# Two weight units meet each incoming tile of x; row halves, squares and factors in a new order at the start

## The edit

The first half of unit 1 is loaded behind tile 1 of x, and the second halves of units 0 and 1 behind tiles 3 and 4, so that both units lie ahead of tile 5. TensorE multiplies each tile of x with unit 0 and with unit 1 before it goes on. The totals and the spreading of the factors move from between the half-row products to places behind the second channel tile of the fifth and of the sixth. The chunks of the rows are rounded (ScalarE) and cut (VectorE) in the order `ROWS_AT`: row sum 0 and row sum 5 come among the tiles of x. The additions of squares stand earlier, and the rounding of the first weight pieces stands behind the copy of the factors.

```diff
-ROW_LO_VECTOR = tuple(range(STRASSEN))
-ROW_ORDER = (0, 1, 2, 3, 4, 5, 6)
-
-TWO_ROWS = [m for m in range(STRASSEN) if len(ROW_SUMS[m]) > 1]
+
+ROWS_AT = ((0, 0), (5, 0), (0, 1), (5, 1), (2, 0), (2, 1), (1, 0), (1, 1), (3, 0), (3, 1), (4, 0), (4, 1), (6, 0), (6, 1))
+
+TWO_ROWS = [m for m, chunk in ROWS_AT if len(ROW_SUMS[m]) > 1 and chunk == 0]
...
         def row_lo_wait(engine, m, chunk):
 
-            mine = [n for n in range(STRASSEN) if (n in ROW_LO_VECTOR) == (m in ROW_LO_VECTOR)]
-            engine.wait_ge(s_lo_dve if m in ROW_LO_VECTOR else s_lo_pool, 2 * mine.index(m) + chunk + 1)
+            engine.wait_ge(s_lo_done, ROWS_AT.index((m, chunk)) + 1)
...
-            load_rows(0)
-            sp.dma_start(w_raw[:, 0, 0:PIECE], a["weights"][0][:, 0:PIECE]).then_inc(first_loaded, 16)
-            load_rows(1)
-            sp.dma_start(w_raw[:, 0, PIECE:UNIT], a["weights"][0][:, PIECE:UNIT]).then_inc(w_loaded[0], 16)
-            for k in range(2, KT):
+            for k in range(KT):
                 load_rows(k)
-            for f in range(1, F_UNITS):
+                if k < 2:
+                    sp.dma_start(w_raw[:, k, 0:PIECE], a["weights"][k][:, 0:PIECE]).then_inc(first_loaded[k], 16)
+                elif 3 <= k < 5:
+                    sp.dma_start(w_raw[:, k - 3, PIECE:UNIT],
+                                 a["weights"][k - 3][:, PIECE:UNIT]).then_inc(w_loaded[k - 3], 16)
+            for f in range(2, F_UNITS):
                 if f >= F_RAW:
                     unit_used(*f_units[f - F_RAW])
                 sp.dma_start(w_raw[:, f % F_RAW, :], a["weights"][f]).then_inc(w_loaded[f % F_RAW], 16)
...
             def up_direct(n):
 
                 s, half = DIRECT[n]
-                if n == 4:
-                    row_totals()
-                elif n == 5:
-                    spread_factors()
-                elif n == 6:
+                if n == 6:
                     pe.wait_ge(rstd_done, 1)
                 if half == 0:
                     f_raw_wait(pe, s)
                 for k in range(KT):
+                    if (n, k) == (4, 2):
+                        row_totals()
+                    elif (n, k) == (5, 2):
+                        spread_factors()
                     mm = nc.tensor.matmul(bank(n)[:, 0:HN], w_raw[:, s, k * P:(k + 1) * P],
                                           gained[:, k, half * HN:(half + 1) * HN], start=k == 0, stop=k == KT - 1)
                 mm.then_inc(direct_done, 1)
 
             def up_first():
 
-                pe.wait_ge(first_loaded, 16)
+                def meet(s, k):
+                    if k == 0:
+                        pe.wait_ge(first_loaded[s], 16)
+                    elif k == KT // 2:
+                        f_raw_wait(pe, s)
+                    for half in range(2):
+                        mm = nc.tensor.matmul(bank(2 * s + half)[:, 0:HN], w_raw[:, s, k * P:(k + 1) * P],
+                                              gained[:, k, half * HN:(half + 1) * HN], start=k == 0, stop=k == KT - 1)
+                    return mm
+
+
                 for k in range(KT):
-                    if k == KT // 2:
-                        f_raw_wait(pe, 0)
                     pe.wait_ge(gained_done[k // (KT // 2)], k % (KT // 2) + 1)
-                    for half in range(2):
-                        mm = nc.tensor.matmul(bank(half)[:, 0:HN], w_raw[:, 0, k * P:(k + 1) * P],
-                                              gained[:, k, half * HN:(half + 1) * HN], start=k == 0, stop=k == KT - 1)
+                    mm = meet(0, k)
+                    if k == KT - 1:
+                        mm.then_inc(direct_done, 2)
+                    if k == 1:
+                        meet(1, 0)
+                    if k >= 1:
+                        mm = meet(1, k)
                 mm.then_inc(direct_done, 2)
...
             up_first()
-            for n in range(2, len(DIRECT)):
+            for n in range(4, len(DIRECT)):
                 up_direct(n)
...
-            def round_rows_1(m):
-                for chunk in range(2):
+            rows_rounded = [0]
+
+            def round_rows_1(count):
+                for m, chunk in ROWS_AT[rows_rounded[0]:rows_rounded[0] + count]:
                     if m in TWO_ROWS:
                         act.wait_ge(row_sum_done, 2 * TWO_ROWS.index(m) + chunk + 1)
                     else:
                         act.wait_ge(gained_done[ROW_SUMS[m][0][0]], 2 * chunk + 2)
                     copy(s_hi[:, m, 2 * chunk:2 * chunk + 2, :], whole_rows(m, chunk), s_hi_done)
+                rows_rounded[0] += count
 
             first_squares(0)
-            round_rows_1(0)
+            round_rows_1(4)
             first_squares(1)
             first_squares(2)
             act.dma_start(params[:, KT:N_PAR], a["params"][:, KT:N_PAR]).then_inc(params_loaded, 16)
             first_squares(3)
-            round_rows_1(1)
-            round_rows_1(2)
-            round_rows_1(3)
+            round_rows_1(4)
             row_deviation()
             load_table(ACT.Silu)
-            round_pieces(4)
-            round_rows_1(4)
+            round_rows_1(2)
             act.wait_ge(rstd_spread, 1)
             copy(rstd1[:], ps[:, 6 * BANK:6 * BANK + LOC], rstd_done)
+            round_pieces(4)
+            round_rows_1(2)
 
             def memory_squares():
                 act.wait_ge(mem_loaded, 16)
@@ -1298,7 +1301,7 @@
 
             gate_silu(0, 1)
             round_pieces(F_CUT)
-            round_rows_1(5)
+            round_rows_1(2)
             gate_silu(0, 0)
             act.dma_start(mem_tok[:], a["mem_in"]).then_inc(mem_loaded, 16)
...
                     if i < FIRSTS:
                         begin_results(g, i)
-                    if (g, i) == (1, 1):
-                        round_rows_1(6)
...
-            def sum_rows(m):
+            def sum_rows(m, chunks=range(2)):
 
                 first, op, second = ROW_SUMS[m]
                 i = TWO_ROWS.index(m)
                 if i >= 3:
 
                     row_lo_wait(dve, TWO_ROWS[i - 3], 1)
-                for c in range(2):
+                for c in chunks:
...
 
-            def own_row_lo(m):
-                for chunk in range(2):
-                    cut_rows(nc.vector, dve, m, chunk, s_lo_dve)
+            rows_cut = [0]
+
+            def own_row_lo(count):
+                for m, chunk in ROWS_AT[rows_cut[0]:rows_cut[0] + count]:
+                    rows_cut[0] += 1
+                    dve.wait_ge(s_hi_done, rows_cut[0])
+                    s = slice(2 * chunk, 2 * chunk + 2)
+                    cut(s_lo[:, m, s, :], whole_rows(m, chunk), s_hi[:, m, s, :], s_lo_done)
...
             dve.wait_ge(gain_loaded, 16)
-            for k in range(5):
-                gain_rows(k)
-            own_row_lo(0)
+            gain_rows(0)
+            gain_rows(1)
+            sum_rows(5, range(1))
+            own_row_lo(1)
+            gain_rows(2)
+            own_row_lo(1)
+            gain_rows(3)
+            sum_rows(5, range(1, 2))
+            gain_rows(4)
+            own_row_lo(1)
+            add_first_squares(1)
             gain_rows(5)
-            add_first_squares(1)
+            own_row_lo(1)
             gain_rows(6)
+            add_first_squares(2)
             gain_rows(7)
-            add_first_squares(2)
             sum_rows(1)
-            sum_rows(3)
             add_first_squares(3)
             end_first_squares()
-            own_row_lo(1)
+            own_row_lo(2)
+            sum_rows(3)
+            first_factors()
             own_row_lo(2)
             make_sums(2)
-            first_factors()
             sum_rows(4)
-            own_row_lo(3)
+            own_row_lo(2)
             dve.wait_ge(rstd_done, 1)
             for n in range(4):
                 take_direct(n)
-            own_row_lo(4)
+            own_row_lo(2)
             make_sums(6)
-            sum_rows(5)
             take_direct(4)
             take_direct(5)
             sum_rows(6)
-            own_row_lo(5)
             take_direct(6)
             take_direct(7)
             hidden_product(0, 1)
@@ -1805,7 +1817,7 @@
                     if i // 2 in ADDED:
                         add_results(g, i)
                     if (g, i) == (1, 1):
-                        own_row_lo(6)
+                        own_row_lo(2)
```

More of the change, by code:

```diff
@@ L429, in program @@
         x_loaded = [sem(f"x_loaded{k}") for k in range(KT)]
-        first_loaded = sem("first_loaded")
+        first_loaded = [sem("first_loaded0"), sem("first_loaded1")]
         f_sum_done, f_hi_done, f_lo_done, f_used = sem("f_sum_done"), sem("f_hi_done"), sem("f_lo_done"), sem("f_used")
@@ L435, in program @@
         gate_scaled, value_scaled = sem("gate_scaled"), sem("value_scaled")
-        row_sum_done, s_hi_done, s_lo_pool, s_lo_dve = (
-            sem("row_sum_done"), sem("s_hi_done"), sem("s_lo_pool"), sem("s_lo_dve"))
```

(4 more changed lines are left out.)

## The computation

```python
def rms_norm(x, g):
    xf = x.astype(jnp.float32)
    y = xf * lax.rsqrt(jnp.mean(xf * xf, axis=-1, keepdims=True) + EPS)
    return (y * g.astype(jnp.float32)).astype(x.dtype)

def swiglu_ffn(h, w_up, w_down):
    a, b = jnp.split(h @ w_up, 2, axis=-1)
    return (jax.nn.silu(a) * b) @ w_down
...
        x = x + 0.5 * swiglu_ffn(rms_norm(x, ffn1_norm[l]), ffn1_w_up[l], ffn1_w_down[l])
```

## Where the time went without the edit

| | |
|---|---|
| time, median of 3 runs | 761.48 us (761.17 to 761.58) |
| the profiled execution | 762.09 us; span of its slowest core 760.3 us |
| spans of the cores | 757.9 to 760.3 us |
| TensorE (PE) busy | 748.5 us, 98% |
| VectorE (DVE) busy | 637.1 us, 84% |
| ScalarE (ACT) busy | 403.2 us, 53% |
| GpSimd (POOL) busy | 306.2 us, 40% |
| share of PE in the chain that ended last | 91% |
| DMA x to SBUF, 8 tiles | 320 KB each, 9.1 us from issue to landing |

### One profiled run, no edit

One profiled execution on the slowest core, in us unless ns is written; L12 is line 12 of the kernel. 1 busy time (PEld: TensorE's weight loads), 2 busy tenths in 40 slices (PEclk: granted clock), 3 DMA queues, 4 the chain that ended last, 5 costly groups with the idle time before them and its releaser, 6 DMA issues.

```text
span 760.3 us, 11868 instructions; the slowest of 8 cores (757.9 to 760.3 us)
## 1 busy us (share of the span) xinstructions
PE 748.5 (98%) x4414; PEld 680.6 (90%) x4414; DVE 637.1 (84%) x885; ACT 403.2 (53%) x639; POOL 306.2 (40%) x212
## 2 busy tenths in 40 slices
PE   7999999999999999999999999999999999999996
PEld 5789999999999999999999998989887777678885
DVE  3889989998989898989797788799668778799996
ACT  3644464444343434353535355552267777688885
POOL 0348886868686868685968600000000000000000
PEclk9999999999999999999999999999999999999999
DMA  8347140404030403131312376694229998899992
GB/s 248 117 141 229 47 158 10 156 12 141 27 139 28 140 28 124 44 112 56 110 58 92 104 220 226 217 287 156 61 71 302 333 299 285 293 319 316 321 317 93
DMA packets 41697, 122.29 MB, mean 161 GB/s; under 512 B 3880, under 2 KB 4008, under 8 KB 41384
## 3 DMA queue, kind: packets, MB, share of 16 engines
q1 hardware_dynamic: 38304, 111.95, 45.6%
q10 hardware_dynamic: 3336, 9.59, 4.3%
HBM read 121.00 MB, written 3.15 MB: 163 GB/s over the span
## 4 chain that ended last, share of the span: by engine, by line
PE 91%; DVE 4%; DMA 2%; issue 2%; ACT 1%; SPq 0%; DVEq 0%; ACTq 0%
PE ps L670 26%; PE ps L672 26%; PE ps L671 26%; PE ps L726 3%; PE ps L857 2%; PE ps L929 1%; DMA x<-x_in 1%; PE ps L1010 1%; DVE w_lo L505 1%; DMA w_raw<-weights 1%; PE ps L1095 1%; ACT w_hi L1165 1%; PE ps L987 1%; PE ps L1043 0%; PE ps L1120 0%
## 5 line engine op out<-in xcount | busy, mean ns | idle before, releaser
L670 PE MATMUL ps<-s_hi,f_hi 128*128 128x320 f32 x560 | 173.2, 309 | 0.0
L672 PE MATMUL ps<-s_hi,f_lo 128*128 128x320 f32 x560 | 172.9, 309 | 0.0
L671 PE MATMUL ps<-s_lo,f_hi 128*128 128x320 f32 x560 | 172.9, 309 | 0.0
L569 POOL TENSOR_TENSOR f_lo<-w_raw,f_hi 128x512 fp32r<-128x512 f32 x84 | 122.5, 1472 | 22.1 <-ACT f_hi L1174 22.0
L670 PE MATMUL ps<-hid_hi,f_hi 128*128 128x320 f32 x352 | 109.5, 311 | 0.6 <-DVE x L1760 0.3
L672 PE MATMUL ps<-hid_hi,f_lo 128*128 128x320 f32 x352 | 108.7, 309 | 0.0
L671 PE MATMUL ps<-hid_lo,f_hi 128*128 128x320 f32 x352 | 108.7, 309 | 0.0
L670 PEld LDWEIGHTS ps<-s_hi,f_hi 128*128 128x128 f32 x560 | 105.1, 188 | 0.1
L671 PEld LDWEIGHTS ps<-s_lo,f_hi 128*128 128x128 f32 x560 | 105.1, 188 | 0.1
L672 PEld LDWEIGHTS ps<-s_hi,f_lo 128*128 128x128 f32 x560 | 105.1, 188 | 0.0
L505 DVE TENSOR_TENSOR w_lo<-w_raw,w_hi 128x1024 fp32r<-128x1024 f32 x75 | 90.5, 1221 | 7.3 <-ACT w_hi L1165 5.9
(11 more groups left out here) (232 smaller groups left out, 1476.1 us busy)
## 6 DMA issues: line engine op xcount, KB each, us to landing
w_raw<-weights SPq DMA_DIRECT2D x153, 512.0 KB, 6.9
w_wide<-weights SPq DMA_DIRECT2D x54, 512.0 KB, 10.2
x<-x_in SPq DMA_DIRECT2D x8, 320.0 KB, 9.1
bias_rows<-rel_ext ACTq DMA_DIRECT2D x1, 2560.0 KB
bias<-bias_rows ACTq DMA_DIRECT2D x8, 320.0 KB, 7.1
gates<-b_gate ACTq DMA_DIRECT2D x1, 1536.0 KB, 10.9
mem_tok<-mem_in ACTq DMA_DIRECT2D x1, 1024.0 KB, 7.5
w_raw<-weights SPq DMA_DIRECT2D x2, 256.0 KB, 5.3
```

Of the source, the lines that this page charges most:

```text
L569: nc.gpsimd.tensor_tensor(f_lo[:, f_slot(p), :], whole_piece(p)[0], f_hi[:, f_slot(p), :].bitcast(F32), ALU.subtract).then_inc(f_lo_done, 1)
L670: nc.tensor.matmul(dst, sh, mh, start=start, stop=False)
L671: nc.tensor.matmul(dst, sh, ml, start=False, stop=False)
L672: return nc.tensor.matmul(dst, sl, mh, start=False, stop=stop)
```

## A guess before measuring

The prediction took TensorE to bound the kernel from the first product on. Filling 4.05 us of waits, less a 0.5 us gap, gave 3.5 us less: 761.5 - 3.5 = 758.0 us, range 756.9 to 760.0 us.

## On the chip

The edit hardly moved the run time (-0.36%).

The changed kernel took 758.7 us (median of five executions, 758.4 to 759.4 us) against 761.65 us before: ratio 0.9964, 95% interval 0.9953 to 0.9976. By the ratio it is 2.7 us faster. A ratio here is always to the kernel before, run beside the one in question. Five further executions of it, at 776.7 to 777.0 us, had two cores of one die at a granted clock of 0.96 and are left out of the ratio.

The account below looks back on a forecast made before the run.

Parts of the forecast that it names:

- The main cause: At the start: TensorE waits for tiles of x during unit 0; unit 1's products fill the 4.05 us not used.
- What the start gains reaches the end: Behind 48 us: TensorE waits only twice, 0.3 us each, so the start's gain should reach the kernel's end.
- The term of the remaining gap: After tile 1: unit 0 finished near 9.5 us, unit 1's first half or next tile missing; about 0.5 us.
- The late tiles: Last tile of x: gained near 20.5 us, but TensorE, with twice the work per tile, reaches it about 22.5 us.
- Squares and factors: Before the totals: squares end near 25 us, TensorE arrives near 26 us; factors as fast as before, copy before weight pieces.
- the slower side: Squares end some 6 us late, TensorE stands before totals and factors: about 764 us; chance of slower 0.05.
- remark that VectorE has slack: Before group 1: row sum 5's chunks have left VectorE's full stretch, giving slack for the four earlier microseconds.

## Review

### Why the prediction was right, and where its sizes were off

Forecast were 758.0 us, within 756.9 to 760.0 us; measured was a ratio of 0.9964 to the kernel before, which makes 758.9 us.

**The main cause held.** The kernel is faster by 2.7 us because TensorE, busy for 98% of the span, waits far less for the first tiles of x: on the slowest core its waits for tiles and first weights fell from 3.1 us to 1.3 us. The rest of the gain lies at the ends of stretches, of which there are fewer: 8 records that stand alone took 2.42 us, and 8 inside the long stretch about 2.2 us. Thus the matmuls that add the squares over the channels (the totals), or the products now in their place, begin at 25.65 us and not at 28.48 us, 2.8 us sooner. The filling is necessary: the changed kernel with only TensorE's two units per tile and their loads put back to the old order took 764.2 us (ratio 1.0044).

**What the start gains reaches the end: held on the slowest core, not on all.** The forecast took it from TensorE's having next to no waits behind the first group of hidden columns. On the slowest core the second group began 2.83 us earlier, the span was 2.9 us shorter, and two waits of 0.3 and 0.2 us are all there is behind it. Core 3, which had the earliest start, waited 1.4 us for VectorE near 72 us, and of 2.7 us gained its span kept 1.0 us. That did not touch the time, as core 3 was not the slowest.

**The term of the remaining gap was too small, and the gap stood elsewhere.** The sum was 4.05 us of unused TensorE time less 0.5 us for a gap after tile 1, where unit 1's first half or the next tile would be missing. On the slowest core no gap came there; only core 1 had one, 0.67 us for unit 1's first half. The 4.05 us held about 0.2 us of overlap between neighbouring stretches (21.44 us from first product to totals, less 17.61 us for two units without a gap as core 3 of the changed kernel ran them, leaves 3.83 us), and what was still lost was 1.04 us, a gap before tile 1, as that tile was gained from 8.79 us on and not from 7.24 us as before. 3.83 - 1.04 = 2.8 us. The forecast gave this gap no term. Its tile comes at 7.2 to 8.9 us by core, so part of it is chance; but the mean of eight cores was 7.6 us in the kernel before and in the one with only the old loads and units put back, and 7.8 to 8.6 us in the six kernels with the new loads. So the new loads seem to cost some 0.6 us here, although tile 1 is issued at 1.65 us either way. Why is open. The start differs from core to core with the arrival of the tiles: the eight cores won 1.8 to 3.3 us there, 2.5 us on average, and their spans fell by 2.2 us on average, 758.9 to 756.8 us. A forecast taken from the slowest core's waits takes the largest of eight. These terms together put the gain 0.8 us too high, which the range covered.

**The late tiles were hidden as forecast.** The last tile was expected near 20.5 us and came at 21.1 us; TensorE waited for none of the tiles behind tile 1, on any core.

**Squares and factors: right in time, but their weight was underrated.** The squares' sum was expected near 25 us and ended at 24.85 us, and the factors came "as fast as before". But the forecast named the factors and the copy only in passing and gave 0.05 to the slower side, and before the runs I held that the meeting alone would give the whole gain. It does not.

With two units at each tile (the meeting) and the loads for it alone the kernel took 765.5 us (ratio 1.0047). There the five multiplications that make the diagonal of factors ran beside GpSimd's first cuts of weights, took 5.23 us in place of 1.07 us, held TensorE for 3.8 us, and its granted clock then stood near 0.5, the lower level of 1.2 GHz, for some 5 us.

With the factors moved ahead of the weight sums as well, it took 763.2 us (1.0013): the collision was gone, but four cores waited 1.1 to 2.8 us for the squares' sum and lost clock, and the other four, which started 1.1 to 2.4 us ahead, gave it back, with 1.3 us of it in waits for VectorE behind 50 us. The forecast's remark that VectorE has slack once the chunks of row sum 5 stand early fits that, as the changed kernel lacks nearly all of these waits; no run moved the chunks alone.

And the changed kernel with only the factors put behind the weight sums, and the rounding of the first weight pieces ahead of their copy, took 766.0 us (1.0051). So each half of the change alone costs 0.4 to 0.5%, and both together gain 0.36%: the meeting brings TensorE 2.8 us sooner to the totals, and the new order has the squares and the factors there in time, at a price on the tiles that only the meeting hides. That the factors' place matters is shown by moving it; that the places of the squares and of the row halves do is read from the waits alone.

**The other parts.** The places of the totals and of the matmuls that spread the factors, inside the third unit's halves, do not show: with them put back the kernel took 759.2 us (0.9971, interval 0.9961 to 0.9980). The new order of loads by itself cost 2.2 us (1.0029), with later tiles and, on one core, a lower clock.

The Trainium skill, "SBUF — State Buffer", section "Who interferes with whom", has VectorE and GpSimd share one pair of ports, held for a whole instruction by whoever came first, and counts VectorE's multiplication of a tensor by a scalar among the operations that can take it. The trace agrees: where the five multiplications ran beside the cuts, with the factors behind the weight sums, their median was 1.30 us, about as long as one cut of GpSimd's, 1.25 us, and the shortest was 0.27 us.

### What to carry to other kernels

When the saturated engine is brought forward, list everything that has to meet it on its new schedule, and look at which engines will then run side by side: here the same filling of waits came with -0.36%, +0.13% or +0.5% of time by where VectorE's factors, squares and row halves stood. Small operations at the head of a serial chain (sum, root, reciprocal, spreading) go before the bulk work that sets off another engine which slows them. And test the halves of a change by themselves before you call one of them decoration.

### What the runs showed of the hardware

- One 320 KB tile, issued at 1.65 us, was ready for VectorE at 6.4 to 9.4 us by core and kernel.
- Five VectorE multiplications of 128x128 by a scalar took 1.07 us alone and 5.23 us beside GpSimd's float32 subtractions; GpSimd took 2.5 us for two of these, as fast as its fastest anywhere in that trace.
- A wait of 3.8 us took TensorE's granted clock from 1.0 to 0.5 (1.2 GHz) and cost another 2.9 us after it had ended. Shorter waits went either way: with 1.3 us one core lost clock (0.59 from 30 to 36 us), with 1.6 us another kept 1.0. It fell behind waits for tiles too, to 0.52 with one of 1.4 us. The Trainium skill, "TensorE: Matmul & The Clock Gate", section "What's actually happening", names the same two levels, 1.2 and 2.4 GHz; the windows here show 0.50 and 1.00.
